# Value products two steps behind the turning of their chunk instead of one, in a differential attention with gate matmuls between the steps

**Profiler page.** The page is one execution under the profiler, slowest core; times in us unless marked ns, Lnnn a source line. Parts: engine busy times, 40 slices in busy tenths (PEclk is TensorE's granted clock), DMA queues, the critical chain, the costliest instruction groups (busy, mean ns, idle before and its releaser), DMA issues.

```text
span 1738.1 us, 22885 instructions
## 1 busy us (share of the span) xinstructions
PE 1701.3 (98%) x8296; PEld 1418.6 (82%) x8296; DVE 1087.6 (63%) x2151; ACT 665.6 (38%) x1184; POOL 272.3 (16%) x194
## 2 busy tenths in 40 slices
PE   7999999999999999999999998999999899999998
PEld 6888888888788888888888887888888788888887
DVE  5538566645877877747777776777867453424242
ACT  5423233224333323215455454554555442323231
POOL 0000000265522332311110022111111040000000
PEclk9999999999999999999999999999999999999999
DMA  7447999754425433297677558856567865353532
GB/s 242 139 162 298 384 350 335 251 155 144 146 76 167 120 99 114 80 293 242 197 202 233 137 165 247 248 172 179 167 176 224 290 232 189 109 182 112 180 111 71
DMA packets 161886, 331.04 MB, mean 190 GB/s; under 512 B 15714, under 2 KB 60770, under 8 KB 156258
## 3 DMA queue, kind: packets, MB, share of 16 engines
q1 hardware_dynamic: 160610, 327.38, 59.4%
q10 hardware_dynamic: 1152, 2.10, 0.3%
HBM read 218.26 MB, written 111.16 MB: 190 GB/s over the span
## 4 chain that ended last, share of the span: by engine, by line
PE 87%; DVE 5%; DMA 3%; issue 2%; POOL 1%; ACT 1%; SPq 1%; DVEq 0%; ACTq 0%
PE bank L1245 14%; PE bank L1246 14%; PE bank L1247 14%; PE bank L1422 13%; PE bank L1327 5%; PE bank L1329 5%; PE bank L1330 5%; PE bank L1382 5%; PE bank L1354 3%; PE bank L1355 3%; PE bank L1365 3%; DVE e L2181 2%; DVE at_lo L2217 1%; PE bank L1255 1%; PE bank L1402 1%
## 5 line engine op out<-in xcount | busy, mean ns | idle before, releaser
L1327 PE MATMUL bank<-ht,a_op 128*128 128x512 f32 x504 | 196.3, 390 | 2.4 <-DVE stage L1958 1.2
L1330 PE MATMUL bank<-ht,a_op 128*128 128x512 f32 x504 | 196.1, 389 | 0.0
L1329 PE MATMUL bank<-ht,a_op 128*128 128x512 f32 x504 | 196.1, 389 | 0.0
L1720 ACT ACTIVATE e<-e,nbias 128x128 f32<-128x128 f32 (+15 forms) x128 | 153.6, 1200 | 80.7 <-DVE nbias L2190 80.6
L2181 DVE CUSTOM_DVE_ANT_0 e<-bank,zeros 128x512 f32<-128x512 f32 x192 | 124.9, 688 | 90.3 <-PE bank L1355 90.1
L1245 PE MATMUL bank<-ht,w 128*128 128x512 f32 x448 | 174.4, 389 | 0.0
L1246 PE MATMUL bank<-ht,w 128*128 128x512 f32 x448 | 174.3, 389 | 0.0
L1247 PE MATMUL bank<-ht,w 128*128 128x512 f32 x448 | 174.3, 389 | 0.0
L1422 PE MATMUL bank<-ht,w 128*128 128x512 f32 x624 | 168.7, 395 | 0.0
L1229 POOL TENSOR_SCALAR mask<-kc,qc 128x128 f32<-128x128 f32 (+3 forms) x64 | 87.7, 1370 | 495.8 <-DVE mx L2181 495.3
L1382 PE MATMUL bank<-at_hi,v_sl 128*128 128x256 f32 (+1 forms) x576 | 118.9, 285 | 14.7 <-DVE at_lo L2217 14.2
(11 more groups left out here) (188 smaller groups left out, 3515.7 us busy)
## 6 DMA issues: line engine op xcount, KB each, us to landing
w<-split_s SPq DMA_DIRECT2D x92, 512.0 KB, 4.8
raw<-in_w_in SPq DMA_DIRECT2D x64, 512.0 KB, 5.4
split_s<-piece SPq DMA_DIRECT2D x24, 1024.0 KB, 5.7
q_st<-qk_s SPq DMA_DIRECT2D x128, 128.0 KB, 4.9
ring<-gate_s SPq DMA_DIRECT2D x64, 256.0 KB, 3.4
ht_s<-ht SPq DMA_DIRECT2D x6, 2048.0 KB, 9.5
gate_s<-gate_st SPq DMA_DIRECT2D x48, 256.0 KB, 4.9
qk_s<-stage SPq DMA_DIRECT2D x48, 192.0 KB, 3.9
```

Of the source, the lines that this page charges most:

```text
L1327: nc.tensor.matmul(out[:], hi, right[:, k, 0, :], start=k == 0 and not adds, stop=False, skip_group_check=adds)
L1329: nc.tensor.matmul(out[:], hi, right[:, k, 1, :], start=False, stop=False, skip_group_check=adds)
L1330: mm = nc.tensor.matmul(out[:], lo, right[:, k, 0, :], start=False, stop=k == 3, skip_group_check=adds)
L1720: nc.scalar.activation(e, e, ACT.Exp, bias=nbias[G % 2][:, h:h + 1], scale=SCALE, accum_out=esum[G % 2][:, h:h + 1]).then_inc(exp_done, 1)
```

**Starting point.**

| what | before |
| --- | --- |
| time, median of 3 runs | 1739.46 us (1738.71 to 1740.19) |
| the profiled execution's own time | 1740.0 us |
| span of the profiled execution | 1738.1 us |
| granted TensorE clock | 0.999 |
| TensorE matmul, busy | 1701.3 us (98%) |
| TensorE weight load, busy | 1418.6 us (82%) |
| VectorE, busy | 1087.6 us (63%) |
| ScalarE, busy | 665.6 us (38%) |
| chain that ended last | PE 87%, DVE 5%, DMA 3%, issue 2% |

**Computes.**

```python
proj = h @ w_in[layer]
(q, k, v, z_att, gb, gc, u, z_conv, g_att, g_conv) = jnp.split(proj, split_idx, axis=-1)
...
    sc = jnp.einsum('bqhd,bkhd->bhqk', qb, k) * scale
    mask = k_chunk[:, None, None, :] <= (pb // CHUNK)[:, None, :, None]
    sc = jnp.where(mask, sc, jnp.finfo(jnp.float32).min)
    pr = jax.nn.softmax(sc, axis=-1).reshape(b, ATT_HEADS, 2, Q_BLOCK, s)
    a = pr[:, :, 0] - lam * pr[:, :, 1]
    return jnp.einsum('bhqk,bkhe->bqhe', a.astype(v.dtype), v)
...
att = rmsnorm(att, subln_w[layer], SUBLN_EPS) * (1.0 - lambda_init)
att = att.reshape(b, s, ATT_WIDTH) * jax.nn.silu(z_att)
y_att = att @ w_att_out[layer]
...
m = (jax.nn.sigmoid(g_att + merge_bias[layer, 0]) * y_att
     + jax.nn.sigmoid(g_conv + merge_bias[layer, 1]) * y_conv)
```

**Patch.** In even rounds the value products of chunk j move from step j+1 to step j+2, and the round has at least two steps more than chunks to turn, where it had one. The gate matmuls of the round are shared over the new number of steps. The number of instructions and their operands stay as they are; all engines read the same plan.

```diff
         values = max(turns, self.chunks(R - 2)) if turns and R % 2 == 0 else []
-        n = max(len(scores), len(turns) + (1 if values else 0), 1)
+        n = max(len(scores), len(turns) + (2 if values else 0), 1)
         a, b = self.fill[R]
         out = []
         for j in range(n):
             out.append((turns[j] if j < len(turns) else None, scores[j] if j < len(scores) else None,
-                        values[j - 1] if values and 1 <= j <= len(values) else None,
+                        values[j - 2] if values and 2 <= j <= len(values) + 1 else None,
                         (a + (b - a) * j // n, a + (b - a) * (j + 1) // n)))
         return out
```

**Effect.** Change in run time: +0.17%.

The changed kernel takes 1743.2 us (median of 15 runs, 1739.77 to 1745.86) where the kernel before took 1740.19 us beside it (15 runs). The ratio is 1.0017, with a 95% interval of 1.0010 to 1.0025: slower by about 3 us.

The account below looks back on a forecast made before the run. TensorE was taken to bound the attention; about 3 to 7 us off the `at_lo` waits, less perhaps 2 us taken back, gave 1737.0 us, no change or a trace faster, range 1731.0 to 1742.5.

Parts of the forecast that it names:

- What bounds the attention: Attention: TensorE bounds it, losing almost only by value products waiting for `at_lo`, taken as 14 to 20 us.
- How far the wait for `at_lo` shrinks: Value products in the attention: some 23 waits, each shorter by 0.15 to 0.5 us, about 3 to 7 us.
- the longest wait, 2.41 us in a round with one chunk: One-chunk round: 6 gate matmuls in place of 4 between turning and values, so the wait shrinks by about 0.5 us.
- The wait of 1.05 us behind the combine: A round where VectorE runs without a gap through the 1.82 us combine: wait stays, moved by some 0.15 us.
- The reason given for the rounds of three and four chunks: Turning chunk j+2 needs chunk j's `at_lo` (two banks), now stands ahead of the values and takes over their wait.
- The same work stands before the last two chunks' values: Rounds with three or four chunks: work before those values stays as before, apart from a small share of the gates.
- The other side: Fourth chunk's scores: TensorE idles for their bank, some 0.7 us in 14 long rounds, about 1748 us; slower 0.15.
- Square sums at a round's end: Round's end: fewer gates remain to cover the next round's squares, taking back perhaps 2 us.
- the share of gates that the longer round puts ahead of the values: Round with one chunk: half its gate matmuls stood between turning and values, now two thirds.

**Why the prediction was wrong: the values had kept TensorE from running into VectorE's combine.**

**The main cause.** The changed kernel loses about 3 us because in eight rounds TensorE reaches a score bank (one of the three PSUM banks for scores) that VectorE still holds. They are the even rounds in which four chunks are scored. With the value products two steps behind the turning of their chunk, the second step of such a round holds none, so TensorE is ahead of its former place by about one chunk of values; the bank that the fourth chunk's second scores need is freed by VectorE's maximum over the third chunk's first scores, and VectorE does that maximum only after it has combined the two softmax maps, which takes it 1.95 to 2.35 us in these rounds. TensorE waits 1.0 to 1.7 us there, eight times, about 10.6 us, where the kernel before had no such matmul wait. Three runs show that this is the cause. With values two behind in all other rounds and one behind in these eight, the wait was 0.2 us and the kernel took 0.9971 of the time before (0.9961 to 0.9982); with values two behind in these eight alone it took 1.0030 (1.0018 to 1.0041). The third shows that VectorE's order is the reason: with the change whole and the combine put behind the third chunk's maxima and `at_lo` in these rounds, the wait was 0.2 us and the time 0.9935 (0.9922 to 0.9948).

**What bounds the attention: right.** TensorE, with its waits as all that can be won or lost. The busy time of its matmuls is 1701.3 us before and 1701.0 us after.

**How far the wait for `at_lo` shrinks: about the forecast size outside the eight rounds, and missed in them.** (`at_lo` is the remainder that VectorE makes of a turned, that is transposed, chunk for the value products.) I took 0.15 to 0.5 us off each of 23 waits, 3 to 7 us. The matmul waits of the values fell by 8.9 us, from 14.2 to 5.3. Of this, 5.7 us lie outside the eight rounds (11.0 to 5.3 us), within the forecast; the 3.2 us in them gave way to the wait for the bank. A part of the agreement is luck: the longest wait, 2.41 us in a round with one chunk, was to shrink by 0.5 us and is 1.16 us in the changed kernel, but 2.8 us in the kernel that has two behind in all but the eight rounds, whose plan for that round is the same. The wait of 1.05 us behind the combine, which was to stay but for 0.15 us, is 0.92 us: right. The reason given for the rounds of three and four chunks, that turning a chunk two further on takes over the wait, held only for little of it: the turning matmuls wait 0.6 us and their weight loads 4.0 us. In the short rounds the later values won 0.9 us in each of two stretches of six even rounds.

**"The same work stands before the last two chunks' values": right, and the wrong question.** The sum ahead of those values is the same, but its order is not: the values that used to stand ahead of the fourth chunk's scores now stand behind them. In one of the eight rounds VectorE kept the same pace (combine 3.43 us and last `at_lo` 3.44 us later than in the kernel before, in a round that started 3.43 us later), so work that TensorE could have done during the combine was left for after it, and the next round started 4.34 us later. This is the step that failed: the sum asked when `at_lo` is ready and put nothing for the wait for a score bank, which the runs showed to be 10.6 us.

**The other side: named, and given too little weight.** The forecast had this very wait as the strongest way to a slower kernel, 0.7 us in 14 rounds and about 1748 us, with a chance of 0.15. It came with 1.0 to 1.7 us in eight rounds. The sum of the waits, 10.6 us, is near the 10 us that 14 rounds of 0.7 us come to (nearer 1749 than 1748 us), by luck, as each wait was longer and the rounds fewer. The time rose by 3 us only, since the wait replaces others: in the first of the two stretches that hold these rounds 5.3 us of matmul waits for the bank stand where 1.6 us of waits for `at_lo` stood. The two stretches grew by 3.35 and 3.16 us, and the short rounds won 1.85 us back. The rows for it were there: a combine of 1.82 us with no gap on VectorE ahead of it, and three score banks in the code.

**Square sums at a round's end: wrong.** (These are TensorE's sums of squares for the norm; gate matmuls are the independent work laid between the steps.) I took 2 us back for them, as fewer gate matmuls cover the squares. Their matmul wait went down, from 2.8 to 1.1 us. A new wait of 2.5 us for query loads came (0.3 us before), which I had not in the sum; with the extra step alone it stayed at 0.3 us. It does not decide the time: the kernel with the later combine has 1.6 us of it and is the fastest.

**The extra step by itself** costs more than I gave it: alone, with values one step behind, the kernel took 1.0024 of the time before (1.0012 to 1.0036), as fewer gate matmuls in each step raised the wait for `at_lo` from 14.2 to 18.8 us. In the two stretches of the eight rounds it brings 0.9 us each, so the rest of their growth, 2.4 and 2.3 us, comes with the later values. I had counted only the share of gates that the longer round puts ahead of the values.

**What stays open.** Two behind in the other rounds alone (0.9971) and in the eight alone (1.0030) leave about zero together, where the whole change has 1.0017; their intervals only just allow for that. In the attention of the single traces the two halves do add up (4.13 us less and 6.12 us more, against 1.95 us more for the whole), and no run tells whether the rounds act on each other. The later combine was not run without the change, so how much of its gain needs values two steps behind is not known.

The Trainium skill, "Perfetto Trace Analysis", section "Identifying Performance Opportunities", says that the same gap repeating on the engine that should be saturated can mean too little SBUF or PSUM for the next tile. The trace agrees in form, with eight gaps of 1.0 to 1.7 us at the same instruction, each ended by the release of a PSUM bank. Here no further bank was needed, only an earlier release: with the combine put later the wait is 0.2 us.

**What to carry to other kernels.**

When work is moved to a later step to give a producer time, ask what that work had kept apart in its old place: an engine that goes through its instructions in order reaches the next resource sooner, here a score bank held behind a long instruction of VectorE. Follow each engine's order from the buffer's release back to the longest instruction ahead of it, and see whether that instruction can go behind the release; here, on top of the change, this took the time from 1.0017 to 0.9935 of the kernel before. And judge such a change by kinds of rounds, since it won in the short ones and lost in the long ones.

**What the runs showed of the hardware that was not expected.**

Both traces hold one short stretch in which TensorE's granted clock is lower, and in another place. These are windows of the kernel before, first, and of the changed kernel (columns: us, busy us of PE, PEld, DVE, ACT and POOL with counts, granted clock, DMA share, GB/s):

```profile
1370.00:1374.30 4.30, 1.87 (x10) 1.36 (x10) 0.62 (x2) 0.86 (x3) 0.00 (x0) 1.00 1.03 409
1374.30:1379.30 5.00, 4.90 (x17) 4.10 (x18) 1.34 (x3) 1.27 (x4) 0.00 (x0) 0.66 0.31 110
```

```profile
1079.30:1082.70 3.40, 1.76 (x10) 1.32 (x10) 1.59 (x7) 1.55 (x7) 2.16 (x1) 0.97 1.08 286
1082.70:1086.00 3.30, 3.21 (x11) 3.03 (x12) 1.88 (x8) 0.00 (x0) 0.72 (x1) 0.51 1.08 363
```

Ahead of each TensorE had stood still for much of the stretch (busy 1.87 of 4.30 us, and 1.76 of 3.40 us). The granted clock of 0.51 is the level of 1.2 in place of 2.4 GHz (the 0.66 is a mean of both levels). A score product of 384 columns takes 0.52 us there where the same product takes 0.33 to 0.35 us at the full clock, and the ten gate matmuls behind the last square sums take 3.80 us in the kernel before, at the lower level, and 2.54 us in the changed one, at the full clock. So in these two traces a wait of 2.1 and of 1.7 us was followed by a lower clock, which cost about another microsecond behind the first of them. Not every such wait is: one of 2.41 us in the kernel before, ended at 1075.26 us, has a granted clock of 1.00 ahead of it and behind it. As both traces hold one such stretch, it does not by itself say why the traces differ by 1.95 us in the attention and the medians by 3.0 us; that stays open.
